# One program block in place of four: order of the stages, the layer norm and the first sample's keys in a one-core decoder step

## The chip, the cores and the metric

The kernel runs on one core of one Trainium2 chip. The metric is the device time of one execution in microseconds, taken as the median of several runs; lower is better. The engines of the core work side by side and meet only at semaphores: TensorE (PE in the profile, PEld for its weight loads), VectorE (DVE), ScalarE (ACT), GpSimd (POOL) and SyncE (SP), which here only starts transfers.

## The reference

The reference computes one inference step of a one-layer hybrid decoder, for a prompt of 1024 tokens and for 8 sample sequences with one new token each. Width 1024, everything in float32.

```python
rq, rk, rv, rg, fq, fk, fv, ff, ga, gb = split(x @ w_in)           # 6664 columns
rq, rk = rotary(rq), rotary(rk) * 128**-0.5
logf   = log_sigmoid(ff + b_f)
ret_o, state = retention_chunkwise(rq, rk, rv, s0)                  # 4 heads, 128 x 256
# forgetting attention, 8 heads of 64; c = cumsum(logf)
p = softmax(q @ k.T / 8 + c_q - c_k);   fox_o = p @ v               # prompt: causal, 1024 keys
# a sample: 4096 cached keys and values out of 32 pages of 128 rows, and the new one
u_a = (silu(rg) * group_norm(ret_o)) @ w_pa;   u_b = fox_o @ w_pb
mix = (sigmoid(ga) * u_a + sigmoid(gb) * u_b) @ w_o
h   = layer_norm(ALPHA * x + mix, ln1_w, ln1_b)
u, g = h @ w_up, h @ w_gate                                         # 2816 columns each
y   = layer_norm(ALPHA * h + (gelu(causal_conv3(u)) * g) @ w_down, ln2_w, ln2_b)
```

It returns y for both groups, the new keys, values and log forget values, the retention states and the last rows of the convolution.

## The kernel before

All activations are kept transposed: the feature dimension lies on the 128 partitions and the 1032 tokens (1024 of the prompt and 8 samples) in the free dimension, in three chunks of 344 (`chunk(n)`). A float32 product is made from three products of rounded values: `split_hi` (L92 to L97, ScalarE) rounds a weight tile of 128x1024 to `w_hi`, `split_lo` (L100 to L105, VectorE) takes the rest `w_lo`, and `product` (L108 to L125) runs 3 chunks x 8 tiles x 3 matmuls of 344 columns, 72 in all, all of them recorded at line 121. Such a product is called a job. A chunk of job j goes into PSUM bank 0, 1 or 2, and TensorE waits until the result of the job before has been read from it (`bank_free`). Weight tiles are in a ring of two: GpSimd starts the load of tile j (`load_weight`, L85 to L89) when VectorE has split tile j-2.

The program consists of four functions, each of which opened a block of its own (`with nc.Block()`), and at the end of a block all engines wait for each other and for the transfers that the block waits for:

- `prepare` (L189 to L370) loads x, turns it with TensorE into `x_hi` and `x_lo`, makes job 0 (the forget gates), the per-page sums of the cached log forget values into `dec_bias` (L323), and `logf` (L358).
- `fox` (L373 to L679) is the prompt's attention: four pairs of heads, each with jobs for queries, keys and values and then 16 softmax steps. VectorE begins with the sums of `logf` and the clearing of `k_lo_cum` (L612 to L624); only after these does it take the weight split of job 2.
- `retain` (L714 to L1435) begins with four jobs ahead of the heads (J0 to J0+3: query, gate, key, gate of retention head 0). VectorE rotates the chunks of jobs J0 and J0+2 (`rotate`, L1290 to L1302). Between them it multiplies and sums the 16 groups of cached keys of sample 0 (`cache_logits`, L1225 to L1236; one group is 2 pages, one multiplication at L1231 and one sum at L1235), then takes their maximum (`cache_max`), which GpSimd spreads over the partitions (`all_max(0)`, L876), subtracts it (`cache_shift`), and ScalarE takes the exponential (`cache_exp(0, 0)`, L1118). Then come four heads of retention, `body(h)`. In each, two samples are attended to beside the head's six or more jobs: tuples such as `KEYS_A` and `VALUES_A` say how many groups of keys (VectorE) and values (TensorE, L930) are taken after which step. SyncE loads keys of the next sample and values of this one in turn into rings of 4 slots each (L822), in a fixed order; it waits for the slot to be free.
- `finish` (L1446 to L2078) loads the gated values that the heads wrote to DRAM (`gated_raw`, L1534), rounds and splits them (ScalarE L1718, VectorE L1868), multiplies them with w_pa, w_pb and w_o (jobs JA, JB, JO; the job JH before them is a gate that head 3 left over), makes the first layer norm, and then the feed-forward part in three sections of 8, 7 and 7 tiles with `w_down` products between. The layer norm (L1955 to L1990) takes the mean out (`centre`, L1957), sums squares with TensorE (L1646), takes the inverse root (L1765, L1966), multiplies (L1970, VectorE), and applies `ln1_w` and `ln1_b` (L1770, ScalarE), rounds to `x_hi` (L1772) and takes `x_lo` (L1974). TensorE follows tile by tile with the first up and gate products (L1667); the gate product goes to banks 4, 5 and 7. GpSimd makes `acc = ALPHA * h` (L1598) in 24 instructions. The first tile's convolution and gate multiplication are at L1793 to L2012.

Of the kernel before, what the change touches and what calls it, by code (L numbers as in the profile page):

```python
# [7 lines left out]

# [7 lines left out]
F32 = mybir.dt.float32  # L16
# [7 lines left out]
P = 128  # L24
D = 1024
SEQ = 1024
NS = 8
# [26 lines left out]
class Shared:  # L54
    pass

# [51 lines left out]
def product(g, pe, jb, xh, xl, kt=KD, m=P, before=None, ready=None, after=None):  # L108
# [4 lines left out]
    for n in range(NCH):  # L113
        pe.wait_ge(g.bank_free[n], j + 1)
# [74 lines left out]
def prepare(nc, g, a, c, o):  # L189

    with ExitStack() as ctx:
# [17 lines left out]
        total_done, wide_done, rows_turned, rows_copied, bias_mm = (  # L209
            sem(n) for n in ("total_done", "wide_done", "rows_turned", "rows_copied", "bias_mm"))  # L210
# [7 lines left out]
        with nc.Block() as block:  # L218
            @block.sync
            def _(sp):  # L220
                sp.dma_start(g.ident[:], c["ident"]).then_inc(const_land, 16)
                with sp.Fori(0, QB // STAGES) as it:
                    for u in range(STAGES):

                        sp.wait_ge(x_turned, it * (2 * STAGES) + 2 * u + 2)
                        sp.dma_start(stage[u][:], x_in[ds(it * STAGES + u, 1)].rearrange("a p d -> (a p) d")).then_inc(x_land[u], 16)
                sp.wait_ge(x_turned, 2 * QB + 2)
                sp.dma_start(stage[0][0:NS, :], a["x_sample"].rearrange("b t d -> (b t) d")).then_inc(x_land[0], 16)
                sp.dma_start(bf_col[:], a["b_f"].rearrange("d h -> h d"), allow_slow_non_contiguous=True).then_inc(const_land, 16)
                sp.dma_start(later_row[:], c["later_row"]).then_inc(const_land, 16)  # L230
                sp.dma_start(later_page[:], c["later_page"]).then_inc(const_land, 16)

                sp.dma_start(conv_rows[0:16, :], a["state_conv"].rearrange("a b w f -> (a b w) f")).then_inc(conv_land, 16)
                sp.dma_start(conv_rows[16:19, :], a["conv_w"].rearrange("a w f -> (a w) f")).then_inc(conv_land, 16)
                sp.dma_start(conv_rows[19:20, :], a["conv_b"]).then_inc(conv_land, 16)
                sp.dma_start(g.dec_bias[:, :, NPG, :], c["other8"]).then_inc(conv_land, 16)
                sp.wait_ge(conv_land, 64)

            @block.tensor
            def _(pe):  # L240
                pe.nop().then_inc(x_turned, 2 * STAGES)
                pe.nop().then_inc(g.mm_chunk, NCH * RING)
                pe.wait_ge(const_land, 16)

                def turn(q, u, rows_n):

                    for half in range(2):
                        pe.wait_ge(x_split, q * 2 + half + 1)
                        for k in range(4):
                            mm = pe.transpose(bank[2 * (u % 2) + half][:, k * P:k * P + rows_n],  # L250
                                              stage[u][0:rows_n, (4 * half + k) * P:(4 * half + k + 1) * P],
                                              g.ident[0:rows_n, 0:rows_n])
                        mm.then_inc(x_turned, 1)
                with pe.Fori(0, QB // STAGES) as it:
                    for u in range(STAGES):
                        pe.wait_ge(x_land[u], it * 16 + 16)
                        turn(it * STAGES + u, u, P)
                pe.wait_ge(x_land[0], 16 * (QB // STAGES + 1))
                turn(QB, 0, NS)

                for n in range(4):
# [1892 lines left out]
```

## Time and profile before

| what | value |
|---|---|
| median of 3 runs | 2096.11 us (2094.16 to 2099.72) |
| profiled execution | 2099.52 us, its span 2097.8 us |
| TensorE busy | 1969.2 us (94%) |
| VectorE, ScalarE, GpSimd busy | 1144.9, 652.7 and 224.8 us |
| mean granted TensorE clock | 0.983 |
| HBM traffic | 131 GB/s over the span |

The stages in the profiled execution: `prepare` ends at 54 us, `fox` at 362 us, the four jobs ahead of the heads run from 363 to 424 us, the heads to 1029 us, and `finish` takes the rest. A row of the timeline gives the start and the length of an instruction (or of a run of like ones) in us, and in brackets the idle time of its engine ahead of it and what ended that. Line numbers are those of the listing.

### The profile page before, as it was taken

How to read it: one execution, taken by the hardware profiler on the slowest of the kernel's cores; microseconds unless marked ns; L12 is line 12 of the kernel's file. 1: busy time of each engine (PE TensorE's matmuls, PEld its weight loads, DVE VectorE, ACT ScalarE, POOL GpSimd, SP SyncE). 2: the span in 40 equal slices, each digit the busy share in tenths (PEclk: the TensorE clock that was granted, in tenths of full speed). 3: DMA queues.
4: the chain of work that ended last, by engine and by line, in shares of the span. 5: the costliest groups of instructions: out<-in, count | busy, mean ns of one | idle time of the engine just before them, and what ended most of it. 6: DMA issues, size and time to landing. Idle time of an engine off the chain costs nothing.

```text
span 2097.8 us, 38511 instructions
## 1 busy us (share of the span) xinstructions
PE 1969.2 (94%) x14335; PEld 1841.5 (88%) x14335; DVE 1144.9 (55%) x1747; ACT 652.7 (31%) x1211; POOL 224.8 (11%) x254
## 2 busy tenths in 40 slices
PE   7899998799999999989899998899999999999996
PEld 5787897798888888878799996899999999999996
DVE  3555454877867876885433846633322333233348
ACT  4454444134133223313411303632211322123234
POOL 0000000020020020020000100500000000100005
PEclk8999999999999999999999999999999999999999
DMA  3211201787988888886832411111111111111154
GB/s 121 72 32 31 61 21 47 242 308 252 314 273 289 270 273 293 275 309 236 283 109 92 122 50 31 31 41 50 50 40 50 40 49 44 48 50 40 38 161 134
DMA packets 151698, 276.50 MB, mean 132 GB/s; under 512 B 19057, under 2 KB 57966, under 8 KB 151558
## 3 DMA queue, kind: packets, MB, share of 16 engines
q1 hardware_dynamic: 115954, 175.22, 25.1%
q0 software_dynamic: 23264, 82.83, 13.0%
q10 hardware_dynamic: 12368, 16.88, 2.2%
q8 instruction: 79, 1.29, 0.3%
q14 instruction: 33, 0.27, 0.0%
HBM read 247.24 MB, written 27.72 MB: 131 GB/s over the span
## 4 chain that ended last, share of the span: by engine, by line
PE 45%; DVE 3%; ACT 1%; DMA 1%; issue 0%; SPq 0%; ACTq 0%; DVEq 0%
PE bank L121 42%; PE bank L1706 2%; DVE w_lo L2061 1%; DMA gated_raw<-gated_t_scratch 1%; DVE y L2037 0%; DVE ln_stats L2046 0%; DVE z L1957 0%; DVE x_lo L1974 0%; PE bank L1646 0%; ACT z L1770 0%; PE bank L1667 0%; ACT gate L1761 0%; ACT moving_hi L1718 0%; ACT x_hi L1772 0%; PE banks L1667 0%
## 5 line engine op out<-in xcount | busy, mean ns | idle before, releaser
L121 PE MATMUL bank<-x_hi,w_hi 128*128 128x344 f32 (+1 forms) x1896 | 617.7, 326 | 35.7 <-DVE rot_sin L1299 14.4
L121 PE MATMUL bank<-x_lo,w_hi 128*128 128x344 f32 (+1 forms) x1896 | 608.5, 321 | 0.0
L121 PE MATMUL bank<-x_hi,w_lo 128*128 128x344 f32 (+1 forms) x1896 | 608.4, 321 | 0.0
L121 PEld LDWEIGHTS bank<-x_hi,w_hi 128*128 128x128 f32 (+1 forms) x1896 | 356.5, 188 | 52.1 <-issue 32.6
L121 PEld LDWEIGHTS bank<-x_hi,w_lo 128*128 128x128 f32 (+1 forms) x1896 | 356.5, 188 | 1.8 <-issue 0.3
L121 PEld LDWEIGHTS bank<-x_lo,w_hi 128*128 128x128 f32 (+1 forms) x1896 | 356.5, 188 | 1.7 <-issue 0.2
L97 ACT ACTIVATE w_hi<-w_raw 128x1024 fp32r<-128x1024 f32 (+3 forms) x139 | 141.8, 1020 | 407.4 <-PE bank L121 366.2
L121 PE MATMUL bank<-moving_lo,w_hi 128*128 128x344 f32 x744 | 237.5, 319 | 0.0
L121 PE MATMUL bank<-moving_hi,w_hi 128*128 128x344 f32 x744 | 225.3, 325 | 4.8 <-DVE moving_hi L1868 2.5
L104 DVE TENSOR_TENSOR w_lo<-w_raw,w_hi 128x1024 fp32r<-128x1024 f32 (+3 forms) x139 | 164.4, 1182 | 96.3 <-ACT w_hi L97 95.0
L121 PE MATMUL bank<-moving_hi,w_lo 128*128 128x344 f32 x648 | 208.1, 321 | 0.0
L1231 DVE TENSOR_TENSOR cache_keys<-cache_keys,q_wide 128x1024 f32<-128x1024 f32 x128 | 156.5, 1224 | 48.2 <-DMA cache_keys<-in_cache_k_dram 47.9
L1235 DVE TENSOR_REDUCE score<-cache_keys 128x16 f32<-128x1024 f32 x128 | 155.0, 1212 | 0.0
L121 PEld LDWEIGHTS bank<-moving_hi,w_hi 128*128 128x128 f32 x744 | 138.3, 190 | 7.9 <-DVE moving_lo L1868 3.1
L138 PE MATMUL bank<-x_hi,w_hi 128*128 128x344 f32 x384 | 138.0, 359 | 2.5 <-DVE rv_rows L1403 2.5
L121 PEld LDWEIGHTS bank<-moving_lo,w_hi 128*128 128x128 f32 x744 | 139.7, 188 | 0.1
L1997 DVE SCALAR_TENSOR_TENSOR stage<-stage,conv_cols_tile 128x1024 f32<-128x1024 f32 x22 | 28.5, 1296 | 192.0 <-ACT stage L1804 192.0
L138 PE MATMUL bank<-x_hi,w_lo 128*128 128x344 f32 x384 | 123.1, 321 | 0.0
L138 PE MATMUL bank<-x_lo,w_hi 128*128 128x344 f32 x384 | 122.8, 320 | 0.0
L121 PEld LDWEIGHTS bank<-moving_hi,w_lo 128*128 128x128 f32 x648 | 122.7, 189 | 0.0
L89 POOL DMA_DIRECT2D w_raw<-in_w_in_dram x53 | 48.9, 924 | 556.5 <-DVE w_lo L104 429.4
L930 PE MATMUL bank<-cache_vals,score 128*2 128x128 f32 x2048 | 77.9, 274 | 21.1 <-DMA cache_vals<-in_cache_v_dram 16.8
(297 smaller groups left out, 2855.7 us busy)
## 6 DMA issues: line engine op xcount, KB each, us to landing
cache_keys<-in_cache_k_dram SPq DMA_DIRECT2D x256, 256.0 KB, 4.8
cache_vals<-in_cache_v_dram SPq DMA_DIRECT2D x256, 256.0 KB, 5.2
w_raw<-in_w_in_dram POOLq DMA_DIRECT2D x52, 512.0 KB, 6.2
w_raw<-in_w_up_dram POOLq DMA_DIRECT2D x22, 512.0 KB, 4.5
w_raw<-in_w_gate_dram POOLq DMA_DIRECT2D x22, 512.0 KB, 4.5
tail_raw<-in_w_down_dram SPq DMA_DIRECT2D x22, 448.0 KB, 3.7
gate<-gate_t_scratch SPq DMA_DIRECT2D x15, 516.0 KB, 3.5
w_raw<-in_w_down_dram POOLq DMA_DIRECT2D x10, 448.0 KB, 4.3
```

Source lines behind the costliest of these rows:

```text
L89: eng.dma_start(g.w_raw[slot][:, 0:kt, 0:m], src).then_inc(g.w_land[slot], 16)
L97: act.activation(g.w_hi[slot][:, 0:kt, 0:m], g.w_raw[slot][:, 0:kt, 0:m], ACT.Copy).then_inc(g.w_rounded, 1)
L104: dve.tensor_tensor(g.w_lo[slot][:, 0:kt, 0:m], g.w_raw[slot][:, 0:kt, 0:m], g.w_hi[slot][:, 0:kt, 0:m].bitcast(F32), ALU.subtract).then_i ...
L121: mm = pe.matmul(g.bank[n][0:m, 0:TC], w[slot][:, k, 0:m], x[:, k, chunk(n)], start=(k == 0 and i == 0), stop=(k == kt - 1 and i == 2))
L138: mm = pe.matmul(g.bank[n][0:m, 0:TC], w[slot][:, k, 0:m], x[:, k, chunk(n)], start=(k == 0 and q == 0), stop=(k == kt - 1 and q == 2))
L930: mm = pe.matmul(bank[7][32 * j:32 * j + 2, 0:P], score[u][:, i * GRP + p, 2 * j:2 * j + 2], vals[slot][:, p, j * P:(j + 1) * P], start=(f ...
L1231: dve.tensor_tensor(keys[slot][:], keys[slot][:], qb[u][:].unsqueeze(1).to_broadcast([P, GRP, FH * HD]), ALU.mult).then_inc(k_mult, 1)
L1235: dve.tensor_reduce(score[u][:, (i - 1) * GRP:i * GRP, :], keys[slot][:].rearrange("p g (h e) -> p g h e", e=HD), AX.X, ALU.add).then_inc( ...
L1706: mm = pe.matmul(bank[i % NCH][:, 0:hi - lo], w[slot][:, k, :], x[:, k, lo:hi], start=(k == 0 and q == 0), stop=(k == KT - 1 and q == 2))
L1997: dve.scalar_tensor_tensor(act_in[:, 0:SEQ], up[:, 1:1 + SEQ], fc[:, 17:18], act_in[:, 0:SEQ], ALU.mult, ALU.add).then_inc(conv, 1)
L2061: dve.tensor_tensor(g.w_lo[slot][:, 0:KT, :], tail_raw[(i - RING) % LANDS][:], g.w_hi[slot][:, 0:KT, :].bitcast(F32), ALU.subtract).then_i ...
```

## The change

Apart from the indentation, the change does this.

1. The four functions return their five engine programs, and one block runs them one after the other on each engine. Where a stage overwrites what another stage still reads, an explicit wait stands now: for `bias_out` and `bias_mm` in `fox`, for `fo_stored`, `kv_stored` and `lf_out` in `retain`, for the stores of the heads and `fos_stored` in `finish`.
2. In `fox` VectorE takes the scan of `logf` first, then the weight split of job 2, then the clearing of `k_lo_cum`.
3. In `retain` 12 of sample 0's 16 key groups stand ahead of the heads (`KEYS_AHEAD`), the last four, the maximum, the shift and the exponential in head 0. Head 0 has its own tuples `KEYS_A_FIRST` and `VALUES_A_FIRST`.
4. In `finish` `centre(1)` and `centre(2)` stand ahead of a weight split. `ln1_w` is applied by VectorE together with the inverse root, `ln1_b` by ScalarE with the rounding to `x_hi` in one instruction and by VectorE in `x_lo`. The 24 GpSimd instructions for `acc` are gone; ScalarE makes `acc` tile by tile, once in each of the first section's 8 tiles.
5. The second tile's up product waits only for ScalarE's copies of the first tile's up product (`freed=ju + 2`), not for the gate multiplication, and the first tile splits the weight of the next job at its beginning.

```diff
-        with nc.Block() as block:
-            @block.sync
-            def _(sp):
+        def on_sync(sp):
...
+        return Stage(on_sync, on_gpsimd, on_tensor, on_scalar, on_vector)
@@ fox
+                product(g, pe, job(it * 6 + 1, 1, j), g.xh, g.xl,
+                        before=None if pair or w else lambda n: pe.wait_ge(g.bias_out, 4 * n + 4))
...
+            ch = Chain(dve, sum_chain)
             ch.link(dve.memset(ones[:], 1.0))
             ch.link(dve.tensor_tensor_scan(cum[:], ones[0:FH, :], g.lf[:, 0:SEQ], 0.0, ALU.mult, ALU.add))
             ch.link(dve.tensor_scalar(cum[:], cum[:], -1.0, None, ALU.mult))
+            split_lo(g, dve, job(1, 1, 1))
+            ch.link(dve.memset(ones[:], 0.0))
+            dve.wait_ge(g.bias_mm, 4)
+            for r in range(2):
+                ch.link(dve.tensor_copy(k2[own(1 - r), r, :], ones[own(1 - r), :]))
+            ch.link(dve.memset(ones[:], 1.0))
@@ retain
+KEYS_AHEAD = (0, 0, 2, 1, 2, 1, 0, 1, 5)
+AHEAD = sum(KEYS_AHEAD)
+VALUES_A_FIRST = (0, 0, 0, 0, 0, 1) + (1, 1, 0, 1, 1, 1, 0, 1, 1) + (1, 0, 1, 1, 0, 1, 1) + (1, 0, 1, 1)
+KEYS_A_FIRST = (0, 0, 0, 0, 1, 1) + (1, 0, 1, 1, 0, 1, 1, 0, 1) + (1, 1, 1, 0, 1, 1, 1) + (2,)
...
@@ retain, sync, ahead of the first key load
+            sp.wait_ge(g.fo_stored, FH // 2 * 16)
@@ retain, gpsimd: from ahead of the heads to behind loads 6 and 7 of head 0
-                all_max(0)
+                if h == 0:
+                    all_max(0)
@@ retain, scalar, ahead of split_hi of job J0+1
+            act.wait_ge(g.fo_stored, FH // 2 * 16)
+            for u in range(2):
+                act.wait_ge(g.kv_stored[u], FH // 4 * 32)
@@ retain, vector
-                        for i in share(NG, 9, 3 * w + n):
+                    for i in take(KEYS_AHEAD, 3 * w + n):
                             cache_logits(0, 0, i)
-                cache_max(0, 0)
-                cache_shift(0, 0)
...
+                        if h == 0:
+                            for i in share(NG - AHEAD, 3, n) if w == 4 else ():
+                                cache_logits(0, 0, AHEAD + i)
+                            if w == 4 and n == 2:
+                                cache_max(0, 0)
+                            if w == 5 and n == 1:
+                                cache_shift(0, 0)
@@ finish
-                        for k in range(NCH):
-                            pool.wait_ge(h_full, (k + 1) * KD)
-                            pool.wait_ge(h_lo, (k + 1) * KD)
-                            for t in range(KD):
-                                ins = pool.tensor_scalar(acc[:, t, chunk(k)], z[:, t, chunk(k)], ALPHA, None, ALU.mult)
...
+            up_and_gate_of(1, 0, ju, freed=ju + 2)
...
-                        act.activation(z[:, k, chunk(n)], z[:, k, chunk(n)], ACT.Identity, scale=ln_cols[:, 0, k:k + 1], bias=ln_cols[:, 1, k:k + 1]).then_inc(h_full, 1)
-                        act.wait_ge(h_full, n * KD + k + 1)
-                        act.activation(g.xh[:, k, chunk(n)], z[:, k, chunk(n)], ACT.Copy).then_inc(h_hi, 1)
+                    act.activation(g.xh[:, k, chunk(n)], z[:, k, chunk(n)], ACT.Identity, bias=ln_cols[:, 1, k:k + 1]).then_inc(h_hi, 1)
...
+                        act.activation(acc[:, ds(i, 1), :].rearrange("p a t -> p (a t)"), z[:, ds(i, 1), :].rearrange("p a t -> p (a t)"),
+                                       ACT.Identity, scale=ALPHA, bias=fc[:, 20:21]).then_inc(h_scaled, 1)
...
-                split_lo(g, dve, job(JF, JF % 2, 1))
                 centre(1)
                 centre(2)
+            split_lo(g, dve, job(JF, JF % 2, 1))
...
-                    dve.tensor_tensor(z[:, k, chunk(n)], z[:, k, chunk(n)], rstd[:, chunk(n)], ALU.mult).then_inc(normed, 1)
+                dve.scalar_tensor_tensor(z[:, k, chunk(n)], z[:, k, chunk(n)], ln_cols[:, 0, k:k + 1], rstd[:, chunk(n)], ALU.mult, ALU.mult).then_inc(normed, 1)
...
-                    dve.tensor_tensor(g.xl[:, k, chunk(n)], z[:, k, chunk(n)], g.xh[:, k, chunk(n)].bitcast(F32), ALU.subtract).then_inc(h_lo, 1)
+                dve.scalar_tensor_tensor(g.xl[:, k, chunk(n)], z[:, k, chunk(n)], ln_cols[:, 1, k:k + 1], g.xh[:, k, chunk(n)].bitcast(F32), ALU.add, ALU.subtract).then_inc(h_lo, 1)
...
@@ build_program
+        with nc.Block() as block:
+            @block.sync
+            def _(sp):
+                start.sync(sp)
+                prompt.sync(sp)
+                heads.sync(sp)
+                rest.sync(sp)
```

## Rows read from the trace of the kernel before

**Rows 1.** The page, part 1: busy us, share of the span, instructions.
```profile
PE 1969.2 (94%) x14335; PEld 1841.5 (88%) x14335; DVE 1144.9 (55%) x1747; ACT 652.7 (31%) x1211; POOL 224.8 (11%) x254
```

**Rows 2.** The waits of PE: engine, line, waited for, us in total, times, longest.
```profile
PE bank L930 <- DMA cache_vals<-in_cache_v_dram: 16.8, 15, 2.5
PE bank L121 <- DVE rot_sin L1299: 14.4, 6, 2.8
...
PE bank L121 <- PEq L796: 4.3, 1, 4.3
...
PE bank L121 <- DVE stage L2010: 3.3, 1, 3.3
...
PE bank L121 <- PEq L422: 2.7, 1, 2.7
```

**Rows 3.** The timeline from 49 to 69 us, on DVE, ACT and PE.
```profile
49.99 1.22 DVE L358 SCALAR_TENSOR_TENSOR logf<-ff_z,ff_e 8x1032 f32<-8x1032 f32 x1 [3.58 <-ACT ff_e L316]
54.79 0.91 DVE L612 MEMSET ones<- 128x1024 f32 x1 [3.57 <-PEq L218]
...
66.18 1.23 DVE L104 TENSOR_TENSOR w_lo<-w_raw,w_hi 128x1024 fp32r<-128x1024 f32 x1 [0.63 <-DVE k_lo_cum L624]
...
59.53 1.06 ACT L97 ACTIVATE w_hi<-w_raw 128x1024 fp32r<-128x1024 f32 x1 [5.47 <-DMA w_raw<-in_w_in_dram]
...
68.62 0.40 PE L121 MATMUL bank<-x_hi,w_hi 128*128 128x344 f32 x1 [2.55 <-DVE q_hi_lo L645]
```

**Rows 4.** The timeline from 363 to 368 us, on PE.
```profile
363.00 0.40 PE L121 MATMUL bank<-x_hi,w_hi 128*128 128x344 f32 x1 [2.69 <-PEq L422]
...
364.31 0.49 PE L121 MATMUL bank<-x_lo,w_hi 128*128 128x344 f32 x1
```

**Rows 5.** The timeline from 363 to 424 us, on POOL, ACT, DVE and SP.
```profile
363.18 1.77 POOL L89 DMA_DIRECT2D w_raw<-in_w_in_dram  x2 [75.49 <-POOLq L422]
...
370.60 1.06 ACT L97 ACTIVATE w_hi<-w_raw 128x1024 fp32r<-128x1024 f32 x1 [9.92 <-DMA w_raw<-in_w_in_dram]
...
371.69 1.23 DVE L104 TENSOR_TENSOR w_lo<-w_raw,w_hi 128x1024 fp32r<-128x1024 f32 x1 [12.11 <-ACT w_hi L97]
...
369.52 54.52 SPq L822 DMA_DIRECT2D cache_keys<-in_cache_k_dram  x34
```

**Rows 6.** DVE by line from 371 to 423.6 us: busy us, mean ns.
```profile
L1231 DVE TENSOR_TENSOR cache_keys<-cache_keys,q_wide 128x1024 f32<-128x1024 f32 x16 | 19.5, 1217 | 0.3 <-DMA cache_keys<-in_cache_k_dram 0.3
```

**Rows 7.** Windows: length, busy us of PE, PEld, DVE, ACT, POOL, then PEclk, DMA share, GB/s.
```profile
363.00:423.60 60.60, 48.59 (x289) 46.94 (x290) 50.93 (x66) 7.81 (x10) 4.42 (x5) 0.97 0.69 224
423.60:473.40 49.80, 49.80 (x427) 45.58 (x426) 36.96 (x38) 16.61 (x35) 12.86 (x18) 1.00 0.96 333
473.40:496.00 22.60, 22.60 (x178) 19.31 (x176) 11.15 (x19) 8.15 (x20) 1.99 (x3) 1.00 0.71 234
```

**Rows 8.** The timeline from 1033 to 1051 us, on SP and ACT.
```profile
1033.26 12.50 SPq L1534 DMA_DIRECT2D gated_raw<-gated_t_scratch  x8
...
1050.10 1.06 ACT L1718 ACTIVATE moving_hi<-gated_raw 128x1032 fp32r<-128x1032 f32 x1 [0.19 <-DMA gated_raw<-gated_t_scratch]
```

**Rows 9.** The timeline from 1291 to 1324 us, on DVE and POOL.
```profile
1293.01 5.95 DVE L1957 TENSOR_TENSOR z<-z,banks 128x2752 f32<-128x2752 f32 x2
...
1307.30 0.52 DVE L1974 TENSOR_TENSOR x_lo<-z,x_hi 128x344 fp32r<-128x344 f32 x1
...
1317.71 0.78 DVE L1974 TENSOR_TENSOR x_lo<-z,x_hi 128x344 fp32r<-128x344 f32 x1
...
1314.32 8.92 POOL L1598 TENSOR_SCALAR acc<-z 128x344 f32<-128x344 f32 x8 [19.78 <-DVE x_lo L1974]
```

**Rows 10.** The chain of waits from 1284 us on: start us, us, what.
```profile
1284.63 3.02 DVE z L1957
...
1340.23 24.45 PE bank L121 x144
1364.79 22.66 PE bank L121 x144
```

More of the change, by code:

```diff
@@ L9 @@
+from collections import namedtuple
 from contextlib import ExitStack
@@ L700 @@
 KEYS_B = (4, 2) + (1, 1, 1) + (5,) + (1, 1, 0)
-assert all(sum(s) == NG for s in (VALUES_A, KEYS_A, VALUES_A_LAST, KEYS_A_LAST, VALUES_B, VALUES_B_LAST, KEYS_B))
+assert all(sum(s) == NG for s in (VALUES_A, KEYS_A, VALUES_A_FIRST, KEYS_A_FIRST, VALUES_A_LAST, KEYS_A_LAST, VALUES_B, VALUES_B_LAST, KEYS_B))
 def take(counts, e):
@@ new lines, in period @@
+                        load_group(keys, k_land, k_used, ck, n + 1, q, slot, key_ids)
+                        load_group(vals, v_land, v_used, cv, n, q, slot, value_ids)
+            with sp.Fori(0, RH - 1) as h:
+                for u in range(2):
+                    period(h * 2 + u)
+                    sp.wait_ge(new_mult, h * 2 + u + 1)
+                    load_q(h * 2 + u + 2, u)
+            period(NS - 2)
+            with sp.Fori(0, NG // SLOTS) as q:
+                ids = page_ids(NS - 1, q)
+                for slot in range(SLOTS):
+                    load_group(vals, v_land, v_used, cv, NS - 1, q, slot, ids)
@@ L2117, in build_program, with _ @@
         g.lf = fox_part.enter_context(nc.sbuf_tensor("logf", [FH, T], F32))
-        prepare(nc, g, a, c, o)
-        fox(nc, g, a, c, o)
+        start = prepare(nc, g, a, c, o)
+        prompt = fox(nc, g, a, c, o)
         fox_part.close()
-        retain(nc, g, a, c, o)
+        heads = retain(nc, g, a, c, o)
         attention_part.close()
-        finish(nc, g, a, c, o)
+        rest = finish(nc, g, a, c, o)
+        with nc.Block() as block:
[5 more added lines that the diff above has]
+                rest.sync(sp)
+            @block.gpsimd
+            def _(pool):
+                start.gpsimd(pool)
+                prompt.gpsimd(pool)
+                heads.gpsimd(pool)
+                rest.gpsimd(pool)
+            @block.tensor
+            def _(pe):
+                start.tensor(pe)
+                prompt.tensor(pe)
+                heads.tensor(pe)
+                rest.tensor(pe)
+            @block.scalar
+            def _(act):
+                start.scalar(act)
+                prompt.scalar(act)
+                heads.scalar(act)
+                rest.scalar(act)
+            @block.vector
+            def _(dve):
+                start.vector(dve)
+                prompt.vector(dve)
+                heads.vector(dve)
+                rest.vector(dve)
 _INS = ["x_prompt", "x_sample", "cache_k", "cache_v", "cache_logf", "state_ret", "state_conv", "page_table",
```

2853 lines of the change are left out of this document (1418 added, 1435 removed).

## The prediction

> **What bounds the kernel.** I read the page's busy shares first, then TensorE's waits, then the timeline around each long wait. TensorE is busy for 1969.2 of 2097.8 us [rows 1], so at most about 128 us can be had in all, and the change takes no matmul away. It can only gain from TensorE's idle time and from time at the lower clock. TensorE's waits [rows 2] name four places that the change touches: the ends of blocks (2.7 us at line 422, 4.3 us at line 796), the rotation of the jobs ahead of the heads (14.4 us at line 1299), and the wait for the first tile's gate multiplication (3.3 us at line 2010). The largest wait, 16.8 us for cached values, lies in the heads, and the change only moves it.
>
> **The change, place by place.** The sum is made against the profiled execution's own time, 2099.5 us, which is 3.4 us above the median of the runs shown, 2096.1 us.
>
> *A, prepare to fox.* Job 1 needs no new barrier, so TensorE goes straight on, 1.9 us earlier; but what decides is when bank 0 is free again for job 2, and that comes at 68.62 behind VectorE [rows 3]. VectorE ended `logf` at 51.21 and began its clearing only at 54.79. From there the setup takes to 66.18 - 0.63 = 65.55, so 10.8 us. In the new order it starts at 51.2 and holds one more memset (0.91) and the split of job 2 (1.2): 51.2 + 12.9 = 64.1. The split is not late, since ScalarE, whose rounding came at 59.53 after 5.47 us without its weight [rows 3], has that weight long before: GpSimd no longer sits behind the barrier. Bank 0 is then free one chunk of two 0.51 us instructions later, at 65.1, against 68.62. Gain 3.5 us. What is late next is still VectorE, by about 1.1 us. What it may cost: two weight loads of 512 KB now run at 10 to 18 us beside the loads of x. At the 333 GB/s that a full stretch carried [rows 7] that is 1.5 us each if nothing else hides it, and TensorE waits for x there. Bounds 1 and 4.5 us.
>
> [...]
>
> *B, fox to the heads.* This is the largest term. TensorE's last prompt work ends at 363.00 - 2.69 = 360.31 and the fourth job ahead of the heads ends at 423.6: 63.3 us. Four jobs of 72 matmuls are 2 x 22.66 = 45.3 us where nothing waits [rows 10]. The 18.0 us between are: the barrier 2.7 us; the matmuls at the half clock, 0.29 us apart against 0.157, for 3.4 us, so 1.6 us [rows 4]; 12.1 us of waits for VectorE (five gaps of 1.9 to 2.9 us behind rotations and one split, most of the 14.4 us in [rows 2]); and 0.3 us for each restart. VectorE starts 11 us late, because GpSimd's loads of jobs J0+1 and J0+2 are issued at 363.18 and reach ScalarE at 370.60 [rows 5]; from then it is busy without a pause, 50.9 us in this stretch [rows 7]. Afterwards: those two loads are done during the prompt's attention; ScalarE waits for the last store of `fox_t` (362.2 at the latest) and rounds J0+1 by 363.4; VectorE waits for the cosines and sines, which SyncE issues 2.3 us earlier and without 1 MB of weights in front, and begins about 366, 6 us earlier. It has 12 groups in place of 16: a group is a multiplication and a sum, 1.135 us each from start to start (1.22 us long, [rows 6]), so 2.27 us, and 9.1 us leave; cache_max and shift, 3.5 us, leave too. I laid the new order on the job times 360.4 + 11.35 per job: rotations of J0 at 367.6 to 373.9 (bank 0 is wanted at 371.7, free at 369.2), split of J0+2 by 378.4 (wanted at 383.1), split of J0+3 by 388.6 (394.4), rotations of J0+2 at 388.6 to 397.5 (banks wanted at 394.4, 398.2, 402.0, free at 390.2, 392.4, 396.9), split of J0+4 by 398.6 (405.8). Nothing is late by this, the least margin being 1.3 us. Job J0+3 ends at 405.8 to 406 instead of 423.6: gain 17.6 us. If the sines landed as late as VectorE starts now (371.7), the first rotation would hold TensorE for 4.4 us. Bounds 12 and 18.
>
> *What goes into head 0.* Four groups, maximum, shift and sum, 9.1 + 3.9 = 13 us of VectorE. In the 72.4 us after 423.6 it has 48.1 us of work [rows 7], so it fits, to 61 of 72; in the inner loop six of seven steps now carry a group, 3.0 us of work in steps of 3.3 to 3.7 us. The tighter resource is DMA: 0.96 busy, 333 GB/s from 423.6 to 473.4 [rows 7]. The first keys of sample 1 wait until sample 0's last four groups are read. The stream then begins about 8 us after the head's start, where it began 1 us after. By the start of the inner loop TensorE wants 8 value groups, 8.4 MB of keys and values and 3 MB of other data, in 42 us at 0.333 MB per us = 14 MB: enough, with little left for prefetch. `all_max(0)` moves behind two weight loads whose slots are free by 411, and its maximum comes at 424. ScalarE's exponential stands between its copies of job J0+5, which TensorE wants back only at 436. I take 2 us of loss, between 0 and 13.
>
> *C, heads to finish.* TensorE starts job JH 4.3 us earlier and without its half clock, but the next job waits for the eight loads of `gated_raw`: issued from 1033.26, the last reaches ScalarE at 1050.10 [rows 8]. SyncE's last store issue ends at 1031.4, so the loads start 1.85 us earlier. One w_pa tile of 512 KB (GpSimd, now right after JH's split) is out of their way, 1.4 us at the rate of the full stretch. Gain 3.2 us; bounds 1.9 (issue alone) and 5 (the barrier and the tile and nothing new).
>
> *D, layer norm and first tile.* `centre(1)` started at 1293.01, 5.4 us after `centre(0)` ended at 1287.65 [rows 9, 10], because the weight split ahead of it waited for ScalarE. TensorE's sums of squares take 0.6 us a tile and do not speed up, so the first `x_lo` (1307.30) comes at about 1304.3: 3.0 us. Behind it the stream of `x_lo` is 2 x 8 pairs of VectorE instructions, each 0.43 us apart now and at most 0.50 with a third operand, a reciprocal of 2.3 us, and 8 alone; the pairs of chunk 1 were 1.13 us apart behind two ScalarE passes. With 7.6 us of up and gate products a chunk TensorE ends 29.0 us after the first `x_lo`, against 29.6: 0.6 us. The wait of 3.3 us for the gate multiplication goes [rows 2], since the banks are free after ScalarE's copies and the split of the next weight is done by 1332. With it may go the half clock that follows: the first two jobs took 24.45 us instead of 22.66, 1.8 us [rows 10]. Gain 8.7 us; bounds 5 and 9.5. ScalarE's `acc` instruction (1.07 us, eight times) lies in a pause of 2 us ahead of the Gelu and costs nothing; without that pause it would be 8 x 1.07 = 8.6 us, if ScalarE were on the path.
>
> With GpSimd reading `z` beside it, an `x_lo` took 0.78 us against 0.52 alone [rows 9]. [...]
>
> **Sum.** 3.5 + 17.6 + 3.2 + 8.7 - 2.0 = 31.0 us. 2099.5 - 31.0 = 2068.5; less 3.4 for the profiled execution's place, 2065 us.
>
> **Rivals.**
> 1. *Head 0 gives the moved keys back* (VectorE is late for splits and inner products): for it, the inner steps are nearly full, 3.0 of 3.3 us; against it, 11 us of room left in [rows 7]. All 13 us back instead of 2: 2076 us. Chance 0.11.
> 2. *DMA sets the pace.* TensorE arrives 17.6 us earlier, the stream of keys and values only about 10. If a share of 0.96 means full, B gives 10 and no more: 2065 + 7.6 - 2 = 2071 us. For it: 16.8 us of waits for values. Against it: 0.71 in the next stretch. Chance 0.12.
> 3. *The waits, not the barriers, cost.* The one block does not do what it says, as `fo_stored`, the constants and `fos_stored` hold the engines as long: B loses 4.4, A 1.5, C 1.3 us: 2072 us. Chance 0.10.
> 4. *Slower.* The value groups of head 0 starve: `VALUES_A_FIRST` puts 7 in one stage. If each of the 15 groups behind the first waited the longest wait seen, 2.5 us [rows 2], 37.5 us, and the first of these waits brought one half-clock stretch (1.6 us), the 2 us of loss become 39.1: 2099.5 - 33.0 + 39.1 - 3.4 = 2102 us. It decides where a wait passes 33 / 15 = 2.2 us on average. Nothing in the trace comes near. Chance 0.02.
> 5. *More than summed.* [...] Chance 0.05.
>
> My forecast holds 0.60. Faster, same and slower are parted at 0.3% (6 us), which is about what a measurement of this kernel can tell from no change: faster 0.96, same 0.015, slower 0.025. The range runs from 2056 (all upper bounds: 4.5 + 18 + 5 + 9.5 = 37, and a little of case 5) to 2079 (rival 1 with A at its lower bound).
>
> **What would show it.** Right: no PE row waits for PEq; no wait for line 1299 between the prompt and head 0; J0+3 ends about 45.5 us after the last prompt matmul; VectorE's first rotation starts 6 to 7 us after it; the first load of `gated_raw` is issued within 2.5 us of TensorE's last transpose; `x_lo` starts 3 us sooner after the mean, and the second tile's up product follows the transposes at once, at the full clock. Wrong: new waits of TensorE at line 930 or 104 in head 0 above 4 us, x tiles landing later than before, or a half clock at the same places.

## The result: half of the predicted gain, and the profile after

The changed kernel takes 2080.88 us (median of 8 runs, 2074.29 to 2088.89) against 2098.76 us (2094.16 to 2104.08) for the kernel before on the same chip. The ratio is 0.9921, with a 95% interval from 0.9906 to 0.9937: 16.6 us faster (the medians are 17.9 us apart). The direction was right; 2065 us and the range from 2056 to 2079 us were not. The profiled execution took 2082.21 us, its span is 2080.5 us and its mean granted clock 0.981. All gains below are taken from ratios to the kernel before (1% is 21 us), since each set of runs had its own runs of it; an interval of a ratio is 0.10 to 0.28% to each side, 2 to 6 us.

TensorE's busy time and its waits, in the form of [rows 1, 2]: busy time rose by 3.6 us, at a mean granted clock of 0.981 after 0.983, and idle time fell.

```profile
PE 1972.8 (95%) x14335; PEld 1848.5 (89%) x14335; DVE 1145.7 (55%) x1748; ACT 648.8 (31%) x1196; POOL 196.0 (9%) x230
```

```profile
PE bank L936 <- DMA cache_vals<-in_cache_v_dram: 21.2, 18, 3.0
PE bank L251 <- DMA x_stage<-in_x_prompt_dram: 6.9, 3, 5.5
...
PE bank L125 <- DVE rot_sin L1304: 5.1, 2, 2.7
PE bank L125 <- ACT stage L1733: 3.7, 1, 3.7
...
PE bank L936 <- ACT score L1101: 2.1, 2, 1.8
```

The three waits for PEq and the one for the gate multiplication are gone, and the rotation's fell from 14.4 to 5.1 us. In their place stand 4.4 us more for cached values, the wait for ScalarE's stage (place C) and one for the exponential. The start of `fox`, to be held against [rows 3]:

```profile
45.39 1.22 DVE L357 SCALAR_TENSOR_TENSOR logf<-ff_z,ff_e 8x1032 f32<-8x1032 f32 x1 [3.58 <-ACT ff_e L316]
...
61.30 0.39 PE L125 MATMUL bank<-x_hi,w_hi 128*128 128x344 f32 x1 [2.02 <-DVE q_hi_lo L640]
```

From the start of `logf` to job 2 it is 15.9 us, against 68.62 - 49.99 = 18.6: A gives 2.7 us. That `logf` itself is 4.6 us earlier is not the change's work: in a later run of the kernel with its four blocks (before_unchecked) it starts at 44.99. The four jobs ahead of the heads, and what followed (the columns are those of [rows 7]):

```profile
358.00:403.80 45.80, 45.80 (x295) 45.76 (x295) 38.51 (x54) 8.15 (x13) 5.53 (x7) 1.00 0.73 234
403.80:426.40 22.60, 22.60 (x145) 22.38 (x143) 20.94 (x22) 6.04 (x9) 1.91 (x2) 1.00 0.63 201
426.40:453.60 27.20, 20.63 (x209) 17.31 (x209) 17.22 (x16) 8.94 (x22) 6.53 (x11) 0.94 0.98 343
```

In the first row TensorE is busy from end to end: J0+3 ends 45.5 us after the last prompt matmul (358.3), where it took 63.3 us. So B gave 17.8 us; 17.6 had been summed. Then head 0 takes it back. TensorE's rows with a wait there:

```profile
428.26 0.62 PE L936 MATMUL bank<-cache_vals,score 128*2 128x128 f32 x16 [1.80 <-ACT score L1101]
...
432.18 0.62 PE L936 MATMUL bank<-cache_vals,score 128*2 128x128 f32 x16 [1.81 <-DMA cache_vals<-in_cache_v_dram]
...
437.70 1.03 PE L936 MATMUL bank<-cache_vals,score 128*2 128x128 f32 x16 [2.96 <-DMA cache_vals<-in_cache_v_dram]
...
455.98 0.28 PE L936 MATMUL bank<-cache_vals,score 128*2 128x128 f32 x3 [1.90 <-DMA cache_vals<-in_cache_v_dram]
```

They are 8.5 us, and behind the third stands a half-clock stretch (matmuls 0.29 us apart in place of 0.157, a granted clock of 0.52 from 437.7 to 441.1 us, 1.6 us lost): 10.1 us. Measured from the last prompt matmul to head 0's first turned rows of `rv_rows`, the kernel before takes 157.7 us and this one 150.0: of the 17.8 us 7.7 are left, which agrees. From there to TensorE's last transposition of the heads both take the same, 510.8 and 511.1 us.

### The profile page after: what moved, and what is told of

It is laid out like the page before. It is cut to its first block, busy times and chain, and to the rows that moved or that the text cites. A ratio compares the mean times of both kernels' runs of the same rounds, so it can differ in the third digit from the quotient of the medians.

```text
span 2080.5 us, 38447 instructions
## 1 busy us (share of the span) xinstructions
PE 1972.8 (95%) x14335; PEld 1848.5 (89%) x14335; DVE 1145.7 (55%) x1748; ACT 648.8 (31%) x1196; POOL 196.0 (9%) x230
## 4 chain that ended last, share of the span: by engine, by line
PE 71%; DVE 14%; SPq 5%; issue 4%; DMA 4%; ACT 2%; ACTq 0%; DVEq 0%; POOL 0%; POOLq 0%
PE bank L125 52%; PE bank L142 4%; SPq L823 3%; PE bank L1714 3%; DVE score L1238 2%; PE bank L497 2%; PE bank L509 2%; DVE cache_keys L1234 2%; SPq L815 2%; DMA cache_keys<-in_cache_k_dram 1%; PE bank L936 1%; DMA cache_vals<-in_cache_v_dram 1%; DVE w_lo L108 1%; PE banks L481 1%; PE banks L483 1%
```

## The experiments

Three marks in TensorE's rows are used below: the stretch just named, "prompt to rows"; the start of job 2; and the heads' last transposition (of `dec_out`). A mark is read from one profiled execution of each kernel. The letters of the theories are those of the expectations and have nothing to do with the places A to D: P is the prediction, D means that the transfers themselves set the pace of head 0, Q that a transfer's place in SyncE's queue does, R that SyncE's own program does. Times in the profiles of one program differ by some us: the four pairs of heads in the prompt held 30.7 us at the half clock in the profiled execution above and 10.2 to 23.9 us in eleven others with the same code there, and the last prompt matmul ended between 350.4 and 359.2 us.

| kernel | what | median us | ratio to before, 95% |
|---|---|---|---|
| all16_ahead | changed, all 16 key groups ahead | 2084.7 | 0.9942 [0.9925, 0.9960] |
| values_early | changed, 4 value groups ahead on SyncE | 2106.3 | 1.0041 [1.0026, 1.0055] |
| raw_early | changed, 3 gated tiles early | 2073.5 | 0.9889 [0.9865, 0.9912] |
| old_norm | changed, old layer norm and first tile | 2089.9 | 0.9966 [0.9950, 0.9982] |
| values_act | changed, 4 value groups ahead on ScalarE | 2077.1 | 0.9907 [0.9893, 0.9921] |
| half_keys | changed, half of sample 1's keys | 2080.8 | 0.9928 [0.9914, 0.9942] |
| block_only | before, one block | 2093.4 | 0.9988 [0.9978, 0.9997] |
| fox_old_order | changed, old VectorE order in fox | 2081.3 | 0.9938 [0.9924, 0.9951] |
| ids_unchecked | changed, no range checks | 2063.6 | 0.9839 [0.9813, 0.9864] |
| all16_unchecked | all16_ahead, no range checks | 2067.9 | 0.9863 [0.9838, 0.9888] |
| raw_unchecked | raw_early, no range checks | 2055.6 | 0.9807 [0.9779, 0.9835] |
| raw_vals_unchecked | the last with values_act | 2060.5 | 0.9816 [0.9789, 0.9843] |
| before_unchecked | before, no range checks | 2084.5 | 0.9961 [0.9949, 0.9974] |
| block_unchecked | block_only, no range checks | 2080.0 | 0.9930 [0.9917, 0.9943] |
| raw_unchecked_late | raw_unchecked, first value group later | 2058.0 | 0.9820 [0.9808, 0.9833] |

**What takes head 0's gain back.**

```diff
-KEYS_AHEAD = (0, 0, 2, 1, 2, 1, 0, 1, 5)
+KEYS_AHEAD = (1, 2, 2, 2, 1, 2, 2, 2, 2)   # and cache_max, all_max, cache_shift, cache_exp ahead of the heads;
+                                             # VALUES_A_FIRST and KEYS_A_FIRST = VALUES_A and KEYS_A, as before
```

> The changed kernel with all 16 key groups of sample 0, the maximum, the shift and the exponential ahead of the heads again, as before; everything else of the change stays. Theory P (the prediction): the four groups and the maximum are worth their VectorE time less 2 us, so this kernel is 9 to 11 us slower than the changed one, about 2090 us, with the waits for line 1304 back and the first rotation still early. Theory D (the transfers set the pace of head 0): TensorE comes to head 0 some 10 us later, but the 8.5 us of waits in head 0 for cached values and the exponential (426 to 456 us) go, because sample 1's keys and sample 0's values start to be read no later than before. Net 0 to 3 us slower, 2081 to 2084 us, and TensorE ends head 0's first product part at the same time within 3 us.

4.4 us slower, with 13.6 us of waits for VectorE back at the four jobs (11.4 of them for rotations) and no wait of head 0 above 0.9 us. The prompt to rows takes 154.9 us, against 150.0 to 152.5 in four kernels with the changed head 0. So most of what the moved keys give is taken back; theory P falls. It does not tell by what, nor does it part the keys from head 0's tuple of value groups, which is the old one here.

```diff
+            for slot in range(SLOTS):        # ahead of key groups 12 to 15
+                load_group(vals, v_land, v_used, cv, 0, 0, slot, ids)
...
-                    load_group(vals, v_land, v_used, cv, 0, q, slot, value_ids)
+                    load_group(vals, v_land, v_used, cv, 0, q + 1, slot, value_ids)
```

> The changed kernel, but SyncE starts the first four value groups of sample 0 ahead of its last four key groups, so that 2.1 MB are moved before the heads. Theory D (transfers set the pace): 2.1 MB at the 343 GB/s of the full stretch are 6.1 us; the waits for cache_vals between 430 and 456 us (1.8, 3.0 and 1.9 us) shrink to 1 us in sum, the wait for the exponential (1.8 us) stays: 4 to 7 us faster than the changed kernel, about 2076 us. Rival Q (values wait for their place in SyncE's queue behind keys, and VectorE's late reading of keys holds the whole stream): the later groups are as late as before, less than 1 us gained. Rival V (VectorE holds the last key groups back, since the value loads push them 6 us later): slower by up to 5 us.

25 us slower, further than rival V said. VectorE waited 8.2 us for keys behind the value loads, so TensorE waited 10.7 us for the exponential; then each value load, one ring ahead of TensorE, stood in SyncE's queue in front of the keys that VectorE wanted, and TensorE waited 19 us for `inner_t`. The edit changed the order of the whole period, so it says nothing on D.

```diff
+            own_ids = values_load(pages[0:1, 0:SLOTS * GRP], on ScalarE)   # ahead of split_hi(J0 + 3)
+            for slot in range(SLOTS): for p in range(GRP):
+                    act.dma_start(vals[slot][:, p, :], page).then_inc(v_land[slot], 16)
```

> The changed kernel, but ScalarE starts the first four value groups of sample 0 (eight transfers, 2.1 MB) at about 385 us, behind its work on job J0+1; SyncE's order of key and value groups stays as it is, with those four left out. Theory D (the amount that has to be moved between 424 and 456 us sets the pace of head 0): 2.1 MB / 343 GB/s = 6.1 us less to wait for; the waits for cache_vals in 430 to 456 us (6.7 us) fall below 2 us, the wait for the exponential (1.8 us) stays: 4 to 6 us faster than the changed kernel, about 2076 us. Theory Q (the place in the queue: a value group is late because SyncE waits for VectorE to free a key slot ahead of it): the later groups are late all the same, under 1 us gained. Cost side: if the 2.1 MB hold back the keys that VectorE reads ahead of the heads, cache_max comes up to 4 us later and TensorE waits longer for the exponential.

2.9 us faster (medians: 3.8), which the two intervals do not part from nothing; but there is no wait for cache_vals between 430 and 510 us, and the prompt to rows takes 146.4 us: having four groups there early does help in head 0. The wait for the exponential grew to 3.0 us and the rotation got one of 1.7, as the cost side said.

```diff
-                        load_group(keys, k_land, k_used, ck, 1, q, slot, key_ids)
+                        sp.dma_start(keys[slot][:, p, 0:256], page[:, 0:256]).then_inc(k_land[slot], 16)
```

> The changed kernel, but of sample 1's keys only half of each page's columns are loaded (this leaves out half of that sample's cached keys), so 4.2 MB less are moved between 424 and about 510 us; the order and the number of transfers stay. Theory D: the waits for cache_vals in head 0 up to 460 us (6.7 us) fall below 1.5 us and the half-clock stretch behind the longest goes: 5 to 8 us faster than the changed kernel. Theory Q (slots and order in the queue): the waits stay, under 2 us gained.

No faster (+1.5 us), and the prompt to rows takes 154.8 us. Theory D falls: the first row is the same window (share 0.82 and 268 GB/s in place of 0.98 and 343), the second TensorE's longest wait in head 0. Its waits for cached values up to 460 us are 2.2 and 4.3 us, 6.5 against 6.7.

```profile
426.40:453.60 27.20, 24.96 (x227) 20.84 (x226) 18.73 (x18) 9.07 (x23) 7.06 (x11) 0.87 0.82 268
```

```profile
458.61 0.81 PE L949 MATMUL bank<-cache_vals,score 128*2 128x128 f32 x10 [4.30 <-DMA cache_vals<-in_cache_v_dram]
```

What did not change is SyncE's own rhythm. First the changed kernel, then half_keys, the timeline of SP:

```profile
430.93 0.90 SPq L823 DMA_DIRECT2D cache_vals<-in_cache_v_dram  x2
438.05 0.87 SPq L823 DMA_DIRECT2D cache_keys<-in_cache_k_dram  x2
```

```profile
443.01 1.25 SPq L823 DMA_DIRECT2D cache_vals<-in_cache_v_dram  x2
450.12 0.85 SPq L848 DMA_DIRECT2D cache_keys<-in_cache_k_dram  x2
```

From the end of one row to the start of the next are 6.2 and 5.9 us; after each four key and four value groups the gap is at least 5.9 us, in every kernel so far, and the eight rows between are 1.1 us apart. The program has SyncE read 16 page numbers there, each with a lower and an upper bound (line 815). The timeline shows no row in the gap, the view of line 815 does: from 432.4 to 437.7 us of the changed kernel 2 `TENSOR_LOAD` of `page_list` (0.52 us each), 17 `FUSED_REGOPS` (median 0.147 us) and 16 `SEQ_ASSERT` (0.018 us). Rounds of the changed kernel begin at 438.05, 453.81 and 470.25, 15.8 and 16.4 us apart; eight rows 1.1 us apart and the gap of 5.9 make 14.7 us, my estimate of the shortest. TensorE starts head 0's first eight value groups from 428.26 to 455.98, waits included, so four in 15.8 us. So the next edit takes the checks away:

```diff
                 return nc.values_load_multi_w_load_instructions(pages[0:1, at], [mybir.EngineType.SP],
-                                                                min_val=0, max_val=POOL - 1)[1]
+                                                                min_val=0, max_val=POOL - 1,
+                                                                skip_runtime_bounds_check_because="page_table holds page numbers of the pool")[1]
```

> The changed kernel, but SyncE reads the page numbers without the two range checks of each (32 instructions fewer per round of four key and four value groups). Half the key traffic changed nothing, and between the last transfer of a round and the first of the next SyncE pauses for 5.9 us in all kernels so far, with 8 x 1.1 us of issuing beside it: a round takes 15.7 us, and TensorE wants four value groups in about that time. Theory R (SyncE's own program sets the pace of the stream): the pause falls to about 2 us, a round to 11 to 12.5 us, where the transfers themselves become the limit (4.2 MB at 343 GB/s are 12.2 us); the waits for cache_vals fall from 21 to under 10 us over the whole kernel, and in head 0 from 6.7 to under 2: 6 to 11 us faster than the changed kernel. Theory D (the transfers): the pause is filled with transfers under way, no more than 2 us gained.

17.2 us faster than the changed kernel: theory R, and more than its 6 to 11. Over the whole kernel line 815 has 64 `TENSOR_LOAD` as in the changed kernel, but 28 `FUSED_REGOPS` and no `SEQ_ASSERT` in place of 540 and 512. Its window and its waits for cached values:

```profile
426.40:453.60 27.20, 26.27 (x258) 22.03 (x257) 21.20 (x22) 8.99 (x22) 7.88 (x11) 0.96 1.05 374
```

```profile
PE bank L937 <- DMA cache_vals<-in_cache_v_dram: 9.9, 11, 2.0
```

Here the transfers carry 374 GB/s, so the 343 GB/s at a share of 0.98 had not been their limit. The waits for cached values between 426 and 456 us fell from 6.7 to 0.9 us. The shortest gap between rounds is 2.1 us:

```profile
437.89 1.45 SPq L824 DMA_DIRECT2D cache_vals<-in_cache_v_dram  x2
441.45 0.85 SPq L824 DMA_DIRECT2D cache_keys<-in_cache_k_dram  x2
```

A round did not fall to 11 to 12.5 us, as theory R said: two in head 0 take 15.2 and 15.0 us. SyncE now has pauses inside a round (1.9, 2.4 and 4.5 us), where it waits for VectorE to free a key slot (8.6 us from 424 to 460 us): there VectorE's reading of keys sets the pace. The prompt to rows takes 145.6 us, 5.4 less than the mean of 151.0 with the checks, and the rest of the heads 496.8 in place of 511.1 us: the pace lay on all heads, not on head 0 alone.

> As the last, with all 16 key groups of sample 0 ahead of the heads. It tells what the moved key groups are worth where SyncE does not set the pace: theory R with the prediction's sum: 9 to 11 us slower than the last kernel, since TensorE comes to head 0 13 us later and nothing takes it back. If the difference stays at 3 to 5 us as with the checks, something else in head 0 (the transfers or VectorE) takes it back.

By the ratios 5.0 us slower than ids_unchecked (medians 4.3), which is neither clearly P nor its rival. By the mark it is P: 156.3 us from the prompt to the rows against 145.6, 146.1 and 145.3 in the three kernels with the changed head 0 on SyncE, so 10 us and more. Over the whole profiled execution ids_unchecked has 73 us at the half clock and this one 57, which at 0.46 lost per us (1.6 in 3.4) is 7 us the other way: its last prompt matmul ends 4.0 us later, and from the last transposition to the end it takes 4.0 us more. Whether that is chance or belongs to the kernels stays open.

> The kernel before, with nothing changed but SyncE's page numbers read without range checks. If SyncE's pace bound the heads there as well (16.8 us of waits for cached values), it gains about as much as the changed kernel did, 13 to 18 us, to 2078 to 2083 us. If it bound only the new head 0, where TensorE comes earlier, it gains under 5 us.

8.2 us faster than before (medians 10), below the 13 to 18 of the first case and above the 5 of the second. The marks part the two: behind head 0's rows the heads take 496.7 us in place of 510.8, the same 14 us as in the changed kernel, but the prompt to rows takes 157.3 against 157.7. So the pace lay on the heads of both kernels, and on the beginning of head 0 only in the changed one, where TensorE comes earlier. Why less than 14 us of it shows in the time stays open; 3 us of it are the clock by my estimate (33.6 us at the half clock behind the heads in place of 27.2, at 0.46 lost per us).

With the checks gone on both sides the change itself is worth more: 0.9839 / 0.9961 = 0.988, about 26 us (medians 21), in place of 16.6. The intervals of the two ratios make that uncertain by some 6 us.

```diff
# block_only: the changed kernel with the old fox order, the 16 groups ahead and the old finish; block_unchecked: the same without range checks
```

> The kernel before with one block in place of four and nothing else: the old order in fox, all 16 key groups ahead of the heads, the old layer norm and first tile. By the prediction the boundaries are worth 1.9 us (A), about 8 of B's 17.6 (2.7 barrier, 1.6 half clock, about 4 of earlier loads), and 3.2 (C): 13 us faster than before. By what the changed kernel's trace shows, C gives nothing (the stores of head 3 hold it), and of B the transfers leave 3 to 5 us: 4 to 7 us faster than before, about 2090 us.

2.5 us faster than before (interval 0.6 to 4.6), not the 13 by the prediction's terms. It still waits 14.3 us for rotations, and 3.4 us at job JA.

> The one-block kernel without the rest of the change (block_only), page numbers read without range checks. block_only was 2 to 3 us faster than before. If SyncE's pace hid the gain of the boundaries, this kernel is now 6 to 9 us faster than before_unchecked (1.9 + 4.3 + what of C is left); if VectorE's rotations and the stores of head 3 take it back, it stays at 2 to 4 us.

6.5 us faster than before_unchecked by the ratios, 4.5 by the medians, at the lower end of what was said. That the boundaries are worth more with the pace gone is likely but not shown: the intervals of this gain and of the 2.5 us above meet.

**What holds job JA (place C).** In the changed kernel SyncE starts the gated tiles only at 1023.73, 4.2 us after TensorE's last transposition (1019.49); with the barrier it was 4.45 us. Ahead of them in its program stand the four small stores of `fox_sample_t`, which need that transposition. Then the eight tiles take their time. SP, ACT and PE, to be held against [rows 8]:

```profile
1020.30 2.84 SPq L861 DMA_DIRECT2D fox_t_scratch<-fox_sample_t  x4
1023.73 12.43 SPq L1546 DMA_DIRECT2D gated_raw<-gated_t_scratch  x8
```

```profile
1041.06 1.06 ACT L1725 ACTIVATE moving_hi<-gated_raw 128x1032 fp32r<-128x1032 f32 x1 [1.59 <-DMA gated_raw<-gated_t_scratch]
```

```profile
1034.91 0.66 PE L125 MATMUL bank<-moving_hi,w_hi 128*128 128x344 f32 x1 [3.75 <-ACT stage L1733]
...
1043.45 0.43 PE L125 MATMUL bank<-moving_hi,w_hi 128*128 128x344 f32 x1 [1.92 <-DVE moving_lo L1882]
```

```diff
+            for p, n in enumerate((0, 4, 5)):   # behind rn_out, ahead of fos_out and of the last stores
+                sp.dma_start(g.g_raw[:, n, :], g.g_dram[n]).then_inc(g.raw_land[p], 16)
```

> The changed kernel, but three of the eight gated tiles (those whose place in SBUF is free: 0, 4 and 5) are loaded ahead of the last stores of head 3, and the other five behind them; the tiles are rounded in that order. Theory S (what held job JA was the landing of head 3's last two stores, 5.4 us after their issue, and 4.2 MB behind it, not the barrier): TensorE's waits of 3.7 and 1.9 us behind job JH shrink to 1 us or less, with the half-clock stretch after the first: 5 to 7 us faster than the changed kernel, about 2075 us. Rival W (the read rate is what counts and the early loads only slow down the last value groups): less than 2 us.

6.7 us faster than the changed kernel by the ratios, whose intervals meet (medians 7.4; raw_unchecked below repeats it). By the marks 3.9 us are C's, as the times from the last transposition to job JA below show. So it is the late start of the tiles that costs. But the cause that I gave for it is wrong: in the changed kernel the two stores of head 3 land 2.9 us after their issue (the median of the two; issued by 1018.34), before the four small stores are through at 1023.14. The landing holds only here, where it comes after 7.1 us beside the early tiles. These start at 1011.84, the others at 1023.89 and in 6.99 in place of 12.43 us. From the last transposition to job JA it is 11.5 us (the job between takes 11.3) against 15.4. One wait is left, 2.6 us, for the tiles behind the stores:

```profile
1011.84 1.29 SPq L868 DMA_DIRECT2D gated_raw<-gated_t_scratch  x3
...
1023.89 6.99 SPq L1559 DMA_DIRECT2D gated_raw<-gated_t_scratch  x5
```

```profile
1031.86 0.66 PE L125 MATMUL bank<-moving_hi,w_hi 128*128 128x344 f32 x1 [2.55 <-DVE moving_lo L1899]
```

**The layer norm and the start of fox (places D and A).** old_norm takes `finish` as it was before, in the one block.

> The changed kernel with the layer norm, acc and the first tile as before (points 4 and 5 of the change undone). Theory P: place D is worth 8.7 us, so 7.5 to 9.5 us slower than the changed kernel, about 2089 us, the 3.3 us wait for the gate multiplication back. Rival: the clock's stretches make most of it, and only the 3.0 us of the earlier x_lo stay: 3 to 4 us slower.

9.4 us slower (medians 9.1), with the 3.3 us wait back. The prediction's D stands. fox_old_order puts VectorE's clearing first and the split of job 2 last again.

> The changed kernel with VectorE's old order at the start of fox (clearing of k_lo_cum, sums of logf, then the weight split of job 2). By the prediction the order lets job 2 start 1.2 us earlier than otherwise (the split no longer waits behind the chain of copies, and the one block gives the rest of A's 3.5 us); the profile of the changed kernel shows job 2 at 61.3 in place of 68.6. If the order makes it: job 2 starts at 64 to 65 us and this kernel is 3 us slower than the changed one. If the block alone makes it: no difference beyond 1 us, within the noise of the half-clock stretches in the prompt.

The ratios say 3.6 us, with intervals that meet, the medians 0.4. The trace decides: from `logf` to job 2 it is 15.8 us (45.88 to 61.7), as in the changed kernel. In both orders VectorE has all of this work, the split included, ahead of its reading of bank 0, which TensorE waits for. What differs cancels: the new order has one more memset (0.91 us), the old one waits 1.62 us for TensorE's last page sums where the new one idles 0.49 us.

**Together.**

> The changed kernel with the early gated tiles (raw_early) and without the range checks. The two gains lie in different stages and should add: 7 us of the one and 6 to 11 of the other: 2063 to 2068 us. If both had only moved the same wait, it ends within 2 us of the better one.

2055.6 us, below the 2063 to 2068 said, and 23.9 us below the changed kernel by the ratios, 17.2 + 6.7 = 23.9 summed: they add (to the tenth by luck, with intervals of 3 to 6 us).

> The last kernel with the first four value groups of sample 0 started by ScalarE ahead of the heads as well. With SyncE's pace gone the head's first value groups should be there anyway, so by theory R this gives 0 to 2 us, and by theory D 4 us as it did before.

1.9 us slower than the last, within the noise; the exponential came later (a wait of 3.4 us). No gain is left there.

```diff
-VALUES_A_FIRST = (0, 0, 0, 0, 0, 1) + (1, 1, 0, 1, 1, 1, 0, 1, 1) + ...
+VALUES_A_FIRST = (0, 0, 0, 0, 0, 0) + (1, 1, 1, 1, 1, 1, 0, 1, 1) + ...
```

> raw_unchecked with head 0's first value group one step later (behind the first part of job 6 in place of the last chunk of job 5), where the exponential is there. The wait of 2.9 us for line 1113 goes, and the half-clock stretch after it; the value groups behind are one step denser. 1 to 3 us faster than raw_unchecked, 2053 to 2055 us; if the values then come late instead, no difference.

The wait of 2.9 us is gone from the trace (1.3 us for a copy by ScalarE is there instead), the time is not lower: 0.9820 against 0.9807, inside both intervals. The best two kernels are raw_unchecked and this one, at 2055.6 and 2058.0 us, 1.8 to 1.9% below the kernel before.

## Why the prediction was half right

- **A, 3.5 us.** 2.7 us measured, inside 1 to 4.5. The reason given was half wrong: the block gives it all, the order of VectorE's work nothing (fox_old_order). Job 2 came 0.8 us later than summed, 0.5 of them a pause of VectorE behind `logf`. The x tiles did not land later: TensorE's waits for `x_stage` are 6.9 us after 8.5 us before, the longest 5.5 and 5.4. The early weights were issued at 10.24 and 14.96 us, among the loads of x, and the 1.5 us priced for each did not show in these waits.
- **B, 17.6 us.** 17.8 us at the end of J0+3, with no wait on the way, as laid out. VectorE's first rotation came at 366.12, 7.8 us after the last prompt matmul, where 6 to 7 was said: SyncE's constants held it (1.8 us to 364.48).
- **Head 0, a loss of 2 us.** This is the step that failed: 10.1 us. The prediction had the right sign to look for (new waits at the values above 4 us: there are 6.7) and the right rival in its effect, "DMA sets the pace", which priced it at 7.6 in place of 2. But neither that rival nor the sum named the cause. "Enough, with little left for prefetch" divided bytes by the rate of the fullest window and took SyncE's order to cost nothing. Half the key bytes changed nothing; without range checks the waits of that window fell from 6.7 to 0.9 us. About 5.4 us of the 10.1 are SyncE's checking of page numbers (the mean mark of four executions with the checks, which spread by 2.5 us, against one without); the rest is the exponential (1.8 us), the half-clock stretch (1.6 us) behind the wait of 2.96 us, as the one of [rows 4] stood behind 2.69 us, and 1.3 us not assigned. The same pace lies on the kernel before, but not on its first 150 us behind the prompt, where TensorE came later. What `VALUES_A_FIRST` adds to the loss was not tried by itself.
- **C, 3.2 us.** Nothing came, and its lower bound (1.9) was no bound. Of the 1.85 us for the earlier start 0.2 is left: the four small stores take 2.84 us of issuing in place of 1.78, and 0.6 us pass from their end to the first load. The tile of w_pa out of the way gave nothing either: the last gated tile reaches ScalarE 17.3 us after the first load's issue, where it was 16.8. The rate was not the term (and at the 333 GB/s named the tile would have been 1.6 us, not the 1.4 of the sum). Loads 5 to 8 wait for ScalarE to have rounded tiles 1 to 4, and the first tile landed 5.7 us after its issue (before: 3.6), for a reason that the trace does not show. TensorE came 4.3 us earlier and waited for it, 3.7 and 1.9 us. Rival 3 ("the waits, not the barriers, cost") comes nearest, for C alone. SyncE's wait in that stretch:

```profile
SPq L1546 <- ACT moving_hi L1725: 9.3, 4, 5.1
```

- **D, 8.7 us.** By the marks 3.2 us from the first `centre` to the first `x_lo` and 5.0 us behind it, 8.2 us; by old_norm 9.4. Behind it are the 3.3 us wait and the 1.8 us of half clock; the 0.6 us of a shorter stream did not come, since TensorE ends the first tile 29.6 us after the first `x_lo` in the kernel before and 29.7 here. The second tile's products follow at once, each pair in 22.64 us:

```profile
1312.94 0.74 PE bank L1672 x3
1313.68 3.75 PE banks L1672 x24
1317.43 7.54 PE bank L1672 x48
1325.09 22.64 PE bank L125 x144
```

- **The clock (rival 5).** A chance of 0.05 for more than was summed made a rare case of what is the spread of every run: single executions of the changed kernel range from 2074 to 2089 us with mean clocks of 0.987 to 0.980. No run shows the term for case 5 in the lower end of the range, 3 us below the 2059 us of the upper bounds alone (2099.5 - 37 - 3.4); the runs showed this spread in its place, and the range should have carried it.

2.7 + 17.8 - 10.1 + 0 + 8.2 = 18.6 us by the marks; 16.6 (13 to 20) by the ratio. Against the 31.0 summed, 8.1 are missing in head 0, 3.2 in C, 0.8 in A and 0.5 in D, and B gave 0.2 more.

## What to carry to other kernels

Before a stream of transfers is called bound by bandwidth, look at the issuing engine's rows for a gap of constant length at each turn of its loop, in kernels with other bytes: here 6.2 and 5.9 us with all and with half of sample 1's keys, and 2.1 us when SyncE's own program was shorter. A barrier that goes leaves the instructions that stood before it in the queue, and here they were no faster without it (2.84 us of issuing for the four small stores after 1.78); look whether the load behind them could go ahead of them instead (6.7 us by the ratios, 3.9 by the marks). And where an edit brings an engine to a stage earlier, price the stage by its slowest producer per item, not by bytes over rate, which gave 2 us for head 0 where 10.1 were lost.

## What was not expected of the hardware

- With sixteen page numbers read and checked, SyncE's gap is 5.9 us or more; unchecked the shortest is 2.1 us, and the kernel is 17.2 us faster. Yet SyncE's timeline has only about 8 us of transfers in a round of 15.8 us: the instructions of line 815 are not in it, though its own view has them.
- A DMA share of 0.98 at 343 GB/s was not full: 374 GB/s at 1.05 followed in the same window, and 393 and 383 GB/s stood in the windows from 444 to 448 and from 448 to 452 us of the kernel before.
- The same code had 10.2 to 30.7 us of half clock over the prompt's four pairs of heads from one execution to the next. 0.001 of the mean granted clock goes with about 1.1 us, over the 112 executions of the changed kernel and the fifteen others, each held against its own kernel's mean.
